# Softmax rows transposed by a product with a diagonal matrix of reciprocal sums

### What is the reference?

```python
def _fox_block(q, cq, qpos, k, v, ck, kpos):
    s = jnp.einsum('bqhd,bkhd->bhqk', q, k).astype(jnp.float32) * (HEAD_DIM ** -0.5)
    s = s + (jnp.transpose(cq, (0, 2, 1))[..., :, None] - jnp.transpose(ck, (0, 2, 1))[..., None, :])
    mask = kpos[None, :] <= qpos[:, None]
    s = jnp.where(mask, s, -jnp.inf)
    p = jax.nn.softmax(s, axis=-1)
    return jnp.einsum('bhqk,bkhd->bqhd', p.astype(v.dtype), v)
```

### What does the change do?

The multiplication of the row by the reciprocal sums is replaced by one of the identity matrix by them, into a new tile `DG`; the transposes, which TensorE made as moves with the identity as moving operand, are now ordinary float32 products of the unscaled row with `DG`. The tile `ones` shrinks to one column.

```diff
-        ones = sb("ones", [P, P])
+        ones = sb("ones", [P, 1])
...
+            DG = sbp("DG", [P, P])
...
-                    S.copy(onesr[:], ones[:]).then_inc(e["or"], 1)
+                    S.copy(onesr[:], ones[:].to_broadcast([P, P])).then_inc(e["or"], 1)
...
                                 o.then(V.reciprocal(rrec[0:n], rsum[0:n]))
-                                V.tensor_scalar(PR[0:n, 0:w], PR[0:n, 0:w], rrec[0:n], None, ALU.mult).then_inc(e["pn"], 1)
+                                V.tensor_scalar(DG[0:n, 0:n], ident[0:n, 0:n], rrec[0:n], None, ALU.mult).then_inc(e["pn"], 1)
...
                                     for b in range(i + 1):
-                                        ins = T.transpose(TB[:, 1024 + b * P:1024 + (b + 1) * P], PR[:, b * P:(b + 1) * P], ident[:])
+                                        ins = T.matmul(TB[:, 1024 + b * P:1024 + (b + 1) * P], PR[:, b * P:(b + 1) * P], DG[:], start=True, stop=True)
...
-                                    T.transpose(TB[:, 1024:1024 + DEC], PR[0:DEC, 0:PAST], ident[0:DEC, 0:DEC])
-                                    ins = T.transpose(TB[0:DEC, 1024 + P:1024 + P + DEC], PR[0:DEC, PAST:w], ident[0:DEC, 0:DEC])
+                                    T.matmul(TB[:, 1024:1024 + DEC], PR[0:DEC, 0:PAST], DG[0:DEC, 0:DEC], start=True, stop=True)
+                                    ins = T.matmul(TB[0:DEC, 1024 + P:1024 + P + DEC], PR[0:DEC, PAST:w], DG[0:DEC, 0:DEC], start=True, stop=True)
...
-                                           ones[:, 0:1], start=True, stop=True)
+                                           ones[:], start=True, stop=True)
```

### What does the profiler show before the change?

One profiled execution on the slowest core, in us unless ns is written; L12 is line 12 of the kernel. 1 busy time (PEld: TensorE's weight loads), 2 busy tenths in 40 slices (PEclk: granted clock), 3 DMA queues, 4 the chain that ended last, 5 costly groups with the idle time before them and its releaser, 6 DMA issues.

```text
span 2136.6 us, 36426 instructions
## 1 busy us (share of the span) xinstructions
PE 2035.9 (95%) x12952; PEld 1962.5 (92%) x12952; DVE 1007.8 (47%) x1822; ACT 709.4 (33%) x1457; POOL 501.9 (23%) x763
## 2 busy tenths in 40 slices
PE   4689999999969999999999999999998999999997
PEld 3579999999969999999999999999998999999997
DVE  6455655554534445363545445353564553333332
ACT  5413332333323333333333433433455641111110
POOL 6964554444510101001010100101010112222222
PEclk8799999999979999999999999999999999999999
DMA  6222222221212211212121211212164443332322
GB/s 192 46 64 70 69 57 60 70 70 52 75 48 44 75 35 44 72 34 81 34 82 32 76 39 44 70 34 82 32 231 151 135 155 95 85 95 83 84 84 57
DMA packets 194778, 162.17 MB, mean 76 GB/s; under 512 B 26754, under 2 KB 176428, under 8 KB 193380
## 3 DMA queue, kind: packets, MB, share of 16 engines
q1 hardware_dynamic: 163984, 97.89, 17.5%
q0 software_dynamic: 14704, 51.19, 7.7%
q10 hardware_dynamic: 16036, 12.39, 1.8%
HBM read 124.47 MB, written 36.95 MB: 76 GB/s over the span
## 4 chain that ended last, share of the span: by engine, by line
PE 66%; DVE 1%; ACT 1%; DMA 1%; issue 1%; POOL 0%; SPq 0%; DVEq 0%; ACTq 0%; POOLq 0%
PE GB L188 46%; PE TB L188 9%; PE TB L1820 3%; PE TB L1841 3%; PE TB L1865 1%; PE TB L1924 1%; PE TB L1884 1%; PE TB L1806 0%; DMA out_k_sample<-KO 0%; ACT L1345 0%; PE TB L1803 0%; DMA KO<-zs_s 0%; DMA XL<-zg_s 0%; ACT whi L172 0%; DVE XL L1576 0%
## 5 line engine op out<-in xcount | busy, mean ns | idle before, releaser
L188 PE MATMUL GB<-XH,whi 128*128 128x384 f32 (+1 forms) x2880 | 966.2, 335 | 21.6 <-DVE wlo L176 16.4
L188 PE MATMUL GB<-XH,wlo 128*128 128x384 f32 (+1 forms) x2880 | 944.1, 328 | 0.0
L188 PE MATMUL GB<-XL,whi 128*128 128x384 f32 (+1 forms) x2880 | 941.4, 327 | 0.0
L176 DVE TENSOR_TENSOR wlo<-wraw,whi 128x256 fp32r<-128x256 f32 x544 | 259.8, 478 | 765.6 <-ACT whi L172 762.1
L188 PEld LDWEIGHTS GB<-XH,whi 128*128 128x128 f32 x2880 | 542.9, 188 | 38.8 <-issue 16.9
L172 ACT CAST whi<-wraw 128x256 fp32r<-128x256 f32 x544 | 219.9, 405 | 986.0 <-PE GB L188 812.7
L188 PEld LDWEIGHTS GB<-XL,whi 128*128 128x128 f32 x2880 | 543.2, 189 | 0.0
L188 PEld LDWEIGHTS GB<-XH,wlo 128*128 128x128 f32 x2880 | 542.0, 188 | 0.0
L1253 POOL DMA_DIRECT2D ya_s<-ZR x7 | 4.1, 582 | 735.0 <-DVE ZR L1616 735.0
L1656 DVE RECIPROCAL SQ<-SQ 128x136 f32<-128x136 f32 x128 | 127.6, 997 | 1.1
L188 PE MATMUL TB<-XH,wlo 128*128 128x384 f32 (+1 forms) x384 | 125.8, 328 | 0.0
(11 more groups left out here) (386 smaller groups left out, 2199.9 us busy)
## 6 DMA issues: line engine op xcount, KB each, us to landing
wraw<-in_w_in SPq DMA_DIRECT2D x384, 128.0 KB, 2.2
wraw<-in_w_out SPq DMA_DIRECT2D x128, 128.0 KB, 2.2
xt<-in_x_prompt SPq DMA_DIRECT2D x5, 1024.0 KB, 5.1
NCB<-nc_s POOLq DMA_DIRECT2D x8, 608.0 KB, 5.3
zg_s<-U ACTq DMA_DIRECT2D x8, 544.0 KB, 2.8
XL<-zg_s SPq DMA_DIRECT2D x8, 544.0 KB, 4.7
VR<-zg_s POOLq DMA_DIRECT2D x8, 544.0 KB, 6.0
KO<-zs_s POOLq DMA_DIRECT2D x8, 544.0 KB, 7.5
```

The source lines that it names most:

```text
L176: V.tensor_tensor(wlo[:, s % SPL], wraw[:, s % RAW], whi[:, s % SPL].bitcast(f32), ALU.subtract).then_inc(self.lo, 1)
L188: ins = T.matmul(group(GB if bank is None else bank, b), w[:, s % SPL, kk], x[:, k + kk, c:c + n], start=first and kk == 0 and i == 0, sto ...
```

### How long did it take before?

| what | before |
|---|---|
| median of 3 runs | 2137.13 us (2136.81 to 2138.73) |
| the profiled execution: time, span | 2138.15 us, 2136.6 us |
| TensorE (PE) busy | 2035.9 us, 95% |
| TensorE weight load (PEld) busy | 1962.5 us, 92% |
| VectorE (DVE) busy | 1007.8 us, 47% |
| ScalarE (ACT) busy | 709.4 us, 33% |
| mean granted TensorE clock | 0.982 of full speed |

### What happened to the run time?

The kernel now needs 1.6% more time.

| what | before | after |
|---|---|---|
| median, 6 runs each | 2136.97 us (2134.36 to 2139.07) | 2170.67 us (2169.67 to 2174.89) |
| ratio after / before | | 1.0161, 95% interval 1.0148 to 1.0174 |
| the profiled execution's span | 2136.6 us | 2168.7 us |
| TensorE busy | 2035.9 us | 2074.0 us |
| VectorE busy | 1007.8 us | 994.5 us |

The account below looks back on a forecast made before the run. The prediction took TensorE to bound the kernel between about 740 and 1700 us. It summed 2137.1 + 32.6 (full blocks) + 2 (small transposes) - 2.5 (VectorE) = 2169 us, range 2161 to 2176.

Parts of the forecast that it names:

- 2.5 us given back by VectorE: On VectorE, scaling a 128x128 diagonal instead of the row shortens TensorE's waits and lets projection splits finish earlier: 2.5 us off.
- TensorE is the bound where the change acts: Between about 740 and 1700 us, projection products fill the time around the softmax rows; added TensorE work adds time outside small gaps.
- The 288 full blocks: On TensorE, each of 288 transposes becomes an f32 product costing about 0.114 us more; 32.6 us in the sum.
- The small transposes of the 64-query rows: On TensorE, the 16 smaller transposes of the 64-row block should double as well, adding 1 to 3 us.
- the waits for the scaling: TensorE waited twice for VectorE's row scaling, 4.4 us in all; about 1 us of it was to be given back.
- earlier splits for the projection: VectorE finishes splits for the projection's products at L188 earlier, giving back 1 to 2 us.
- The way to the other side: On TensorE, the diagonal product runs as one instruction at transpose pace, leaving VectorE's saving: about 2133 us; chance of faster 0.03.

### Why was the prediction right?

It was right in the direction and in the time: 2169 us was forecast, from 2161 to 2176, and 2170.67 us was measured. One of its terms, the 2.5 us given back by VectorE, had a wrong cause.

The main cause of the measured outcome is that an ordinary f32 product of a 128x128 block takes TensorE two instructions where the f32 transpose takes one, in a stretch in which TensorE has next to no gaps. All of TensorE's work on the softmax rows went from 44.49 us to 80.13 us, 35.6 us more, and the kernel became 33.7 us slower. With each transpose of a full block made twice, and no product in its place, the work grew by 31.4 us and the time by 31.6 us, so it is the second instruction that costs. With the products alone, the row still scaled by VectorE and multiplied by the identity, the work was 80.12 us and the kernel took 2171.68 us: the whole loss, with none of the diagonal. With the diagonal made but the transposes kept (the rows then not divided by their sums), the work was 44.49 us and the time 2137.90 us: no loss.

| kernel | TensorE's work on the softmax rows, against before | time, against the kernel before beside it |
|---|---|---|
| the whole change | +35.6 us | +33.7 us |
| products alone | +35.6 us | +34.1 us |
| diagonal alone | 0.0 us | +0.3 us, no difference in its interval |
| each transpose twice | +31.4 us | +31.6 us |
| the change, rows and diagonal rounded to bf16 | -14.6 us | -11.3 us |

Point by point:

- That TensorE is the bound where the change acts, so that work added to it is time added: right. The table shows it in both directions, to within 2 us where work was added. The bf16 product took 14.6 us off TensorE's work on the softmax rows, but only 10.6 us off TensorE's whole busy time in that stretch (the rest had overlapped with the projection's products), and the stretch became 10.1 us shorter. Between 700 and 1740 us TensorE was busy for 1031.6 of 1040 us before and 1035.2 after.
- The 288 full blocks at 32.6 us: right. The group went from 41.9 to 74.7 us, 32.8 us more. The kernel before already had a product of the same shape, and its row gave the price.
- The small transposes of the 64-query rows at 1 to 3 us, 2 in the sum: right on the side of more. They went from 2.1 + 1.7 = 3.8 us to 3.4 + 2.6 = 6.0 us, and all work on the softmax rows by 35.6 us, so the share of the small ones was 35.6 - 32.8 = 2.8 us; the two small groups overlap other work on these rows in part, which is why their own sums differ by 2.2 us only.
- 2.5 us given back by VectorE (about 1 us of the waits for the scaling, 1 to 2 us of earlier splits for the projection): this is the step that failed. Its size came out by luck, and its cause was wrong. The diagonal alone changed the time by a ratio of 1.0001 (0.9992 to 1.0010), which has room for 1.7 us of gain at most. The waits behind the scaling were real, but they stood behind rows of 256 and 384 elements, whose scaling of 0.35 and 0.42 us gave way to 0.29 us; TensorE idled 1.25 and 3.06 us there in place of 1.31 and 3.08. I took the sum of the waits and did not look which rows they belonged to. The splits had no wait to come off: between 700 and 1760 us, the 4.1 us that TensorE idled ahead of the projection's products in the kernel before were waits for ScalarE (2.6 us for the tile `QR`, 1.4 us for `SQ`), none for VectorE. In the kernel after, TensorE's idle time from the first of this work to the last did fall by 2.45 us, from 7.30 to 4.85 us. But with the products alone, where VectorE's work is unchanged, it had already fallen by 2.05 us, to 5.25 us: the busier TensorE comes later to the places where it waited, at the longest of them by 1.04 us, and that wait went from 3.08 to 2.03 us. VectorE's share is the other 0.4 us. So the sum came close in part because a gain of another origin stood in for VectorE's.
- The way to the other side, in which the product with the diagonal is one instruction at the transpose's pace and the kernel takes about 2133 us: it did not come about, as 576 instructions in place of 288 show. What it rested on is not far off, though. With bf16 operands the product is one instruction, at 0.057 us apart against the transpose's 0.11, and the kernel took 2126.68 us, 11.3 us less than before. The price of the product is a matter of the operands' type, and bf16 rounds the rows and the reciprocal sums.

The Trainium skill's page "FP8 and Floating Point Precision", under "TensorE Precision Notes", says that true f32 takes four passes through the array. The trace agrees: two instructions 0.11 us apart make 0.22 us for a block of 128 columns in f32, against 0.057 us in bf16, a ratio of 3.9 if the bf16 product is taken as one pass. By the same measure the f32 transpose, one instruction of 0.11 us, takes as long as two passes. The Trainium skill's page "TensorE: Matmul & The Clock Gate", in "Part 4: PE-mode transpose", gives about 275 ns for a 128x128 transpose inside one kernel, beside a figure in isolation that is for bf16. The duration of the f32 transpose here is close to it, 272 ns, but in a run of transposes one cost the kernel 0.11 us: the doubled transposes started 0.11 us apart and added 31.6 us for 288.

Not settled: the two halves of the f32 product also load weights for longer (191 ns against 140 ns) than two transposes do. The doubled transposes had 4.2 us less work than the products (75.92 against 80.12 us). Most of that, an estimated 2.8 us, is the small blocks, which were not doubled; whether the longer load accounts for the remaining 1.4 us wasn't tried. For a product with fp32r operands, in place of f32 or bf16, there is no measured time.

### What carries over to other kernels?

Before a scaling is folded into a transpose as a product with a diagonal, look in the trace for a product of the same shape and type and compare its group's busy time, not its mean duration: on a full TensorE the difference was close to the change in time, and in f32 it was two instructions for one (41.9 to 74.7 us for 288 blocks). Where work is taken off, read TensorE's whole busy time over the stretch too: the group's own fell by 14.6 us with bf16, the whole by 10.6 us. Work taken off an engine that is not the bound is worth what it shortens at the waits that exist, so find which sizes stand ahead of those waits; their sum is only an upper bound (here 4.9 us, and the diagonal alone gained nothing that could be measured). A wait also shrinks when the waiting engine is given more work ahead of it, and that is no saving.

### What did the runs show of the hardware?

- The f32 transpose is one instruction 0.11 us after the one before it, the bf16 product of the same 128 columns one 0.057 us after it, and the f32 product two of 0.11 us. The f32 transpose of a block is thus dearer than a bf16 product that also scales it.
- The weight load's length in the profile did not set the pace: loads of 140 ns (transposes) and 191 ns (halves of an f32 product) both went with starts some 0.11 us apart in the middle of a run.
- The granted clock was 1.00 from 700 to 1770 us in all of these kernels, with 304 transposes of f32 in that stretch, with 592, and with none.
